# First expert weight set loaded from the routing block, and one y store per block in place of two

## The diff under test

The loads of set 0 leave the end of the front's SyncE stream, with one wait on earlier x2 stores, and stand at the start of SyncE's stream in the routing block, ahead of the second half of set 2 and of the projection's stores. In the expert block a y tile goes out in one store of 256 KB, of 128 rows of 2 KB, instead of two of 128 KB; the semaphore's counts are halved, and the store of the last tile, which lies in a tile of its own, no longer waits for the store before it.

```diff
@@ front, SyncE @@
                     store(t)
-                    if t == TILES - 1:
-                        for s in PIECES[0:3]:
-                            piece_from(sp, S, s, S.work[s], slice(0, 1), S.first_loaded[s // DOWN[0]])
                     store_h(t)
-                    if t == TILES - 1:
-                        sp.wait_ge(x2_stored[0], 16 * (TILES // 3))
-                        for s in PIECES[3:]:
-                            piece_from(sp, S, s, S.work[s], slice(0, 1), S.first_loaded[s // DOWN[0]])
...
@@ routing, SyncE @@
+                for s in PIECES:
+                    piece_from(sp, S, s, S.work[s], slice(0, 1), S.first_loaded[s // DOWN[0]])
                 for s in (3, 4, 5):
                     load_piece(sp, S, s, 2, 1, slice(2, 3))
...
@@ experts, GpSimd @@
-                pool.wait_ge(y_stored, n_last * 16 * SIDES + 32 * SIDES)
+                pool.wait_ge(y_stored, n_last * 16 + 32)
...
@@ experts, ScalarE @@
                     if to is y:
-                        act.wait_ge(y_stored, i * 16 * SIDES + 16 * SIDES)
+                        act.wait_ge(y_stored, i * 16 + 16)
...
                     act.wait_ge(y_left, i + 2)
-                    if of is not y:
-                        act.wait_ge(y_stored, i * 16 * SIDES + 16 * SIDES)
-                        act.sem_inc(S.waits_met, 1)
-                    for j in range(SIDES):
-                        act.dma_start(S.y_rows[bass.ds(i * BLOCK, BLOCK), share(D, j)], of[side[j], :])\
-                           .then_inc(y_stored, 16)
+                    act.dma_start(S.y_rows[bass.ds(i * BLOCK, BLOCK), :].rearrange("r (j n) -> j r n", j=SIDES), of[:, :])\
+                       .then_inc(y_stored, 16)
...
-                act.sem_inc(y_stored, 16 * SIDES)
+                act.sem_inc(y_stored, 16)
```

## What the kernel has to compute

```python
h2 = rmsnorm(x, g_ffn[i])                       # x: 1056 tokens x 1024, float32
...
slot_tok = jnp.zeros((n_blocks * DISPATCH_BLOCK,), jnp.int32).at[slot].set(tok_s)
xb = h[slot_tok].reshape(n_blocks, DISPATCH_BLOCK, D)
def expert_block(args):
    xe, e = args
    hid = jax.nn.silu(xe @ w_gate[e]) * (xe @ w_up[e])   # 1024 x 512 each
    return hid @ w_down[e]                               # 512 x 1024
yb = lax.map(expert_block, (xb, blk_e)).reshape(-1, D)
contrib = yb[slot] * gate_s[:, None].astype(h.dtype)
return jnp.zeros_like(h).at[tok_s].add(contrib)
```

## The kernel as it stood

| what | value |
|---|---|
| time, median of 3 runs | 1159.2 us (1157.82 to 1159.44) |
| the profiled execution, its own time | 1160.29 us |
| its span in the trace | 1158.5 us |
| busy: TensorE / VectorE / ScalarE / GpSimd | 93% / 44% / 43% / 26% |
| TensorE busy of 380 to 400 us | 8.76 us, granted clock 0.58 |
| TensorE busy of 400 to 420 us | 19.53 us, granted clock 0.74 |
| TensorE busy of 800 to 960 us | 160.00 us, granted clock 1.00; DMA engines 1.01 of the time, 381 GB/s |
| from one item's gate and up products to the next, in the chain of waits | 11.56 us (463.98 to 475.54) |

### One profiled run, no edit

How to read it: one execution, slowest core, us unless ns; L and a number is a source line. 1 busy time by engine, 2 the same in 40 slices (tenths; PEclk the granted TensorE clock), 3 DMA queues, 4 the chain that set the end, 5 groups by cost and what they waited for, 6 DMA issues and landing times.

```text
span 1158.5 us, 17810 instructions
## 1 busy us (share of the span) xinstructions
PE 1082.8 (93%) x5270; PEld 619.6 (53%) x5271; DVE 510.0 (44%) x660; ACT 499.6 (43%) x684; POOL 296.2 (26%) x315
## 2 busy tenths in 40 slices
PE   5999996999999697999999999899999999989996
PEld 5899985877887352333333333233333333348884
DVE  5588999884322332123112213211312312266785
ACT  6454546662321224245345435434633535533332
POOL 2177876783003001011101011111101111023320
PEclk9999997999999778999999999999999999989998
DMA  8212932311143958989999999999999999965541
GB/s 264 64 55 78 278 96 77 112 55 57 72 151 127 401 207 328 343 297 331 399 395 363 396 397 363 395 397 395 345 395 398 361 398 396 402 218 195 187 140 41
DMA packets 149298, 300.32 MB, mean 259 GB/s; under 512 B 12032, under 2 KB 42784, under 8 KB 149259
## 3 DMA queue, kind: packets, MB, share of 16 engines
q1 hardware_dynamic: 134907, 264.69, 62.2%
q0 software_dynamic: 6512, 22.29, 5.6%
q10 hardware_dynamic: 7840, 12.85, 3.0%
HBM read 261.72 MB, written 38.06 MB: 259 GB/s over the span
## 4 chain that ended last, share of the span: by engine, by line
PE 52%; DMA 4%; issue 2%; SPq 1%; DVE 1%; ACT 1%; POOL 0%; ACTq 0%; DVEq 0%; POOLq 0%
PE ps_gate_up L2114 27%; PE ps_y L2127 13%; DMA raw_weights<-w_exp_up 3%; PE ps_gate L65 2%; PE ps_gate L67 2%; PE ps_gate L66 2%; PE ps_x L2096 2%; PE ps_h L2134 1%; SPq L83 1%; PE ps_h3t L2424 1%; DMA late_room<-y_rows,out_rows 1%; DMA y_rows<-y_tile 0%; ACT weights L111 0%; DVE late_room L2327 0%; DVE late_room L2334 0%
## 5 line engine op out<-in xcount | busy, mean ns | idle before, releaser
L2114 PE MATMUL ps_gate_up<-weights,x_turned 128*64 128x512 f32 x1568 | 351.9, 602 | 2.8 <-issue 2.0
L2114 PEld LDWEIGHTS ps_gate_up<-weights,x_turned 128*64 128x64 f32 x1568 | 110.4, 138 | 209.6 <-issue 209.6
L111 ACT COPY weights<-raw_weights 128x2048 f32 x93 | 174.4, 1898 | 108.1 <-issue 45.6
L111 DVE COPY weights<-raw_weights 128x2048 f32 x93 | 114.3, 1230 | 225.7 <-DMA raw_weights<-w_exp_up 80.3
L2127 PE MATMUL ps_y<-weights,h_turned 128*64 128x512 f32 x784 | 179.0, 598 | 0.9 <-ACT h_turned L2027 0.9
L465 POOL TENSOR_TENSOR conv_pool_taps<-conv_pool_taps,tap_product 128x448 f32<-128x448 f32 (+1 forms) x88 | 135.9, 1544 | 39.5 <-ACT tap_product L571 29.4
L120 POOL COPY token_ids<-item_tokens 128x1 int32 (+1 forms) x48 | 8.7, 181 | 453.5 <-PE ps_x L2096 453.5
L2066 DVE TENSOR_TENSOR hidden<-ps_gate_up,act_gate 128x256 f32<-128x256 f32 x49 | 20.8, 425 | 223.6 <-ACT act_gate L2018 211.4
L916 DVE SCALAR_TENSOR_TENSOR taps_bank<-a_ext,par,taps_bank 128x640 f32<-128x640 f32 (+1 forms) x128 | 101.6, 793 | 3.3
L2127 PEld LDWEIGHTS ps_y<-weights,h_turned 128*64 128x64 f32 x784 | 52.2, 136 | 93.3 <-issue 92.2
L571 ACT ACTIVATE tap_product<-a_ext,par 128x448 f32<-128x448 f32 (+1 forms) x104 | 75.4, 740 | 50.7 <-POOL conv_pool_taps L465 34.0
(11 more groups left out here) (289 smaller groups left out, 1570.7 us busy)
## 6 DMA issues: line engine op xcount, KB each, us to landing
raw_weights<-w_exp_gate SPq DMA_DIRECT2D x124, 512.0 KB
raw_weights<-w_exp_up SPq DMA_DIRECT2D x124, 512.0 KB
raw_weights<-w_exp_down SPq DMA_DIRECT2D x62, 1024.0 KB, 11.8
y_rows<-y_tile ACTq DMA_DIRECT2D x96, 128.0 KB, 5.4
y_rows<-zero_rows SPq DMA_DIRECT2D x16, 512.0 KB, 6.3
x_rows<-x_tile SPq DMA_DIRECT2D x9, 512.0 KB, 2.6
h_rows<-h_tile SPq DMA_DIRECT2D x9, 512.0 KB, 2.9
late_room<-x_rows SPq DMA_DIRECT2D x9, 512.0 KB, 4.5
```

The costliest lines, as they stand in the source:

```text
L111: copy(S.work[s][:, :], raw).then_inc(S.w_ready[s], 1)
L2114: last = pe.matmul(ps_gu[side[j], :, :], x_t[:, c, side[of]], w[:, :, share(D_EXP, j)], start=(k == 0), stop=(k == KD - 1))
```

## On the chip

The kernel now needs 16.8% more time.

| what | before | after |
|---|---|---|
| time, median | 1158.5 us (1157.79 to 1159.44) | 1352.8 us (1351.33 to 1354.23) |
| ratio | | 1.1676, 95% interval 1.1656 to 1.1697 |
| span of the profiled execution | 1158.5 us | 1350.5 us |
| y_tile's evacuation waits for its store | none listed | 314.3 us, 45 times |
| TensorE busy of 600 to 800 us, granted clock | 196.18 us, 0.99 | 164.44 us, 0.90 |

A forecast was written before the change was run, and what follows sets the result against it. The prediction took SyncE's issuing of set 0 to bound the front's end, VectorE's chain routing, and busy TensorE the expert block at 11.56 us an item: 1159.2 - 10.5 - 1.5 = 1147.2 us, 8 times in 10 between 1143.5 and 1151.5.

The forecast's parts named there:

- off the path: Expert block: the single y store's saved issue was said to gain nothing, since a store lands in 5.4 of 11.56 us.
- an issue of 0.5 us an item: Expert block: the single y store was to save ScalarE one issue of 0.5 us an item, without shortening the total.
- A late landing that keeps y's tile busy: Expert block: 256 KB store lands late in nearly full queues; 0.5 us on 48 items, 24 us, about 1171 us; slower 0.03.
- Faster at 0.94: Whole kernel: chance 0.94 of a faster time, against 0.03 within 0.2% and 0.03 slower.
- The end of the front: Before routing: engines wait while SyncE issues set 0 into a full queue; moving it starts routing near 384.4, gaining 10.5 us.
- The projection's stores behind the loads: Routing block: projection stores, now behind set 0, might hold up routing and shrink the gain; no size given.
- The loads ahead of the expert block: Routing block: the queue's work was to stay the same in amount and end by about 412 us as before.
- The last tile's store: End of expert block: issued when its tile is ready, at about 1018, it was to land some 1.5 us earlier.

## Review

### Why the prediction was wrong

The forecast was 1147.2 us, 12 us faster; the kernel took 1352.8 us, 194 us slower.

**Main cause.** The single y store is written with a destination pattern of 2 x 64 rows x 512 floats, and runs on only 2 of the 16 DMA engines. With the same store of 256 KB walked as 128 rows the kernel took 1147.3 us (its halves of y land in wrong places, with the same bytes and packets); that one difference in the access pattern costs 205.5 us. The traces show the spread: while any of y's 2 KB packets is under way in the expert block, there are 1.4 at a time on average in the changed kernel, 2.1 with an outermost dimension of 4, 5.9 in the kernel before and 6.9 with 128 rows. The queue's packet counts agree: 130 an item in the changed kernel, 2 of them the small ones beside the 128 of data; 144 with 128 rows, 16 small; 132 with an outermost dimension of 4, 4 small. The Trainium skill says in "DMA: Bandwidth & Descriptors", under "Why a DMA increments its semaphore by 16 and not by 1", that a DMA uses the largest number of engines up to 16 that divides the slowest dimension of both its patterns, and that each engine used posts one increment. By that rule 2, 4 and 128 give 2, 4 and 16 engines, and the packet counts of all three kernels agree.

**How the two engines bound the block.** A load of weights is spread over all 16 engines and is complete only when the last of them is done. From the first load behind the experts' barrier to the start of the last y_tile evacuation the changed kernel took 775.2 us (425.5 to 1200.7), against 577.5 us before (435.1 to 1012.6). The queues of the loads (q1), the gathers (q0) and the stores of y (q10) in this stretch of the changed kernel, with packets, MB and share of 16 engines:

```profile
q1 hardware_dynamic: 82592, 193.48, 68.0%
q0 software_dynamic: 3840, 12.59, 4.8%
q10 hardware_dynamic: 6110, 12.32, 4.1%
```

If loads and gathers fall equally on 16 engines and y on two, one of the two has an estimated 12.1 + 0.8 + 6.2 = 19.1 MB, or 24.6 GB/s, and each of the other 14 has 12.9 MB, or 16.6 GB/s. The pair working by itself in 611 to 614.5 us moved 51 GB/s, 25.5 an engine, so the two are near their limit for the whole block, and the others stand idle for part of it. In the kernel before an engine had 13.5 MB, 23.4 GB/s. With 4 engines the same estimate gives 15.9 MB for a loaded one in 637 us (427.5 to 1064.5), 25.0 GB/s; with 2 engines and two y tiles, 19.0 MB in 746.4 us (423.4 to 1169.8), 25.4 GB/s. The packets put all stores on the same two engines: with two y tiles 30 stores were issued while the one before was still under way, and yet more than two y packets ran at a time for only 0.7 us in all. For 180 us of the changed kernel's block no more than 3 packets of any queue are under way, against 18 us in the kernel before and with 128 rows.

**Waiting or load.** The wait that the profile names, 314.3 us of ScalarE for the one y tile, is the way the loss shows itself and not what sets its size: with two y tiles that wait was nil and the kernel still took 1324.1 us (one run), with 210.8 us of ScalarE's waiting for weights instead. The 28.7 us between are what the single tile adds: by the estimate above each of the two engines worked at 24.6 of its 25.5 GB/s with it, and at 25.4 without.

**The step that failed.** The prediction took the single store as off the path, "since a store lands in 5.4 us" of the 11.56 us of an item. The 5.4 us were those of another shape, 64 rows outermost, and were carried over to a store twice as large with 2 halves outermost. In the changed kernel one landed 14.5 us after its issue. The single store on 16 engines does land in 5.8 us, so the reasoning held for size and failed on shape: the rearrangement "j r n" in the change, with the same bytes and packets of 2 KB, was taken to cost nothing. Nor did the single store save ScalarE an issue of 0.5 us an item: its one issue took 1060 ns where two had taken 502 ns each.

**The other side.** A late landing that keeps y's tile busy was named as the strongest way to a slower kernel, at 0.5 us an item and 1171 us in all. The mechanism was there, but with 198.1 us over the block against the 128-row store (775.2 - 577.1), 4.0 us for each of 49 items; and the load on two engines that stands behind it was not seen. Faster at 0.94 was far too sure for a change of a DMA's pattern whose landing time no row showed.

**What was right.** The end of the front waited for SyncE, which was still issuing the first expert's loads into a full queue. With these loads moved and the two y stores kept, the kernel took 1150.5 us, a ratio of 0.9914 (0.9897 to 0.993); the forecast for this part was 10.5 us, and the time fell by 8.0 us against the kernel before's 1158.5 and by 9.6 against the 1160.2 of the same series. The idle time ahead of routing went from 11.34 to 1.01 us, and VectorE began routing at 384.56 us, where 384.4 was forecast. The projection's stores behind the loads held nothing up: from there to the experts' first load it took 39.1 us, against 40.2 before, so that load was issued 11.5 us earlier (423.66 against 435.14). The loads ahead of the expert block were said to be through by about 412 us; they ran to about 417 us before and 418 with the move, still before that load, so this did no harm.

**The end.** The last tile's store, no longer behind the one before it, was forecast to bring 1.5 us. With 128 rows it was issued at 1006.84 us where its evacuation began at 1006.07, and the gather began at 1010.47; before, the evacuation began at 1017.23, the first store was issued at 1019.88 and the gather began at 1023.62. So 2.0 us were saved from evacuation to gather (6.39 against 4.40), held now by VectorE's split of the gate weights and not by the store. The times, 1150.5 us with two stores and 1147.3 us with one of 128 rows, point the same way, but their ranges overlap. That the kernel with 128 rows comes within 0.1 us of the forecast is in part chance, as the kernel before took 1158.5 us in one series and 1160.2 us in the other.

**Back to the total.** Of the 205.5 us, 198.1 lie in the expert block, and 7.5 from the last y_tile evacuation to the first gather of the embedding gate (1200.7 to 1217.3 against 1001.4 to 1010.5). TensorE has the same instructions as before and is busy 1144.3 us instead of 1082.8; the granted clock of 600 to 800 us was 0.90 after stretches of waiting, against 0.99. That is a mean over stretches at 2.4 GHz and at 1.2 GHz, and it comes with the waiting: with 128 rows TensorE was busy 1081.5 us.

### What to carry to other kernels

Before two DMAs are merged into one, write down both patterns with their dimensions in order and look at the outermost: merging halves with an outermost dimension of 2 turned a transfer over 16 engines into one over 2, with the same bytes and the same packets of 2 KB. Carry a landing time from one DMA to another only where size and outermost dimensions are alike: here it was 5.8 us with 128 rows and over 14 us with 2 halves, for one size. When a store is on few engines that also carry a stream near its limit, a second buffer helps little (28.7 of 205.5 us here); add up the bytes of the busiest engine. Of the kernels measured with the reference's output, the one with the moved loads and two y stores is the fastest, at 1150.5 us.

### What the runs showed of the hardware

Issuing the store took ScalarE's queue 353 ns with 128 rows outermost, 502 ns for each of the two before, and 1060 to 1084 ns with 2 or 4 outermost. The store of the last tile, written with the same patterns, took only 529 and 555 ns there, so the pattern alone does not set that time; no run shows what does.
